# Hybrid decoder layer on 8 cores: other offsets for the order in which each engine takes the mixer's pieces

**Profiler page.** How to read it: one execution, slowest core, us unless ns; L and a number is a source line. 1 busy time by engine, 2 the same in 40 slices (tenths; PEclk the granted TensorE clock), 3 DMA queues, 4 the chain that set the end, 5 groups by cost and what they waited for, 6 DMA issues and landing times.

```text
span 1157.0 us, 28407 instructions; the slowest of 8 cores (1136.5 to 1157.0 us)
## 1 busy us (share of the span) xinstructions
PE 986.3 (85%) x11624; PEld 559.9 (48%) x11624; DVE 659.5 (57%) x1330; ACT 543.6 (47%) x1124; POOL 182.7 (16%) x247
## 2 busy tenths in 40 slices
PE   3678678789989888897668799899999999899996
PEld 2345456566656656565543344344444444344442
DVE  3843778899897878686554244233433344234444
ACT  3556757586867767674353223311123111323333
POOL 0311244434443423232000000000000000000000
PEclk9879899899989899898669989989999999899998
DMA  8832221221220121112554822210223022301111
GB/s 246 255 100 46 68 93 57 74 76 38 95 89 25 57 84 39 42 39 76 161 156 153 243 78 91 93 35 19 74 87 114 1 73 91 91 1 73 73 73 76
DMA packets 38315, 99.93 MB, mean 86 GB/s; under 512 B 5372, under 2 KB 15514, under 8 KB 38170
## 3 DMA queue, kind: packets, MB, share of 16 engines
q1 hardware_dynamic: 38186, 98.11, 26.8%
HBM read 78.71 MB, written 19.85 MB: 85 GB/s over the span
## 4 chain that ended last, share of the span: by engine, by line
PE 62%; DVE 11%; ACT 10%; DMA 8%; issue 7%; SPq 1%; POOL 0%; DVEq 0%; ACTq 0%
PE ps L1020 19%; PE ps L1008 17%; PE ps L1136 6%; PE ps L1316 4%; DMA stgm<-w_down 3%; PE ps L1093 3%; DMA stgw<-w_in 2%; DMA stgm<-w_up 2%; PE ps L1154 1%; PE ps L1217 1%; PE ps L1210 1%; PE ps L1229 1%; DMA wkv_p<-BHR 1%; DVE KKN L1437 1%; PE ps L1196 1%
## 5 line engine op out<-in xcount | busy, mean ns | idle before, releaser
L1020 PE MATMUL ps<-WDN,actT 128*128 128x512 bf16 (+1 forms) x1088 | 248.3, 389 | 10.5 <-DVE actT L1365 8.7
L1008 PE MATMUL ps<-H2T,WUP 128*128 128x512 bf16 x1024 | 238.8, 396 | 5.6 <-DVE H2T L1358 3.6
L1644 ACT ACTIVATE rl<-ps 128x512 bf16<-128x512 f32 (+1 forms) x160 | 80.0, 512 | 298.3 <-PE ps L1008 286.1
L1020 PEld LDWEIGHTS ps<-WDN,actT 128*128 128x128 bf16 (+1 forms) x1088 | 107.6, 99 | 146.3 <-DVE actT L1365 14.0
L1008 PEld LDWEIGHTS ps<-H2T,WUP 128*128 128x128 bf16 x1024 | 102.9, 101 | 137.8 <-issue 47.6
L1611 DVE SCALAR_TENSOR_TENSOR X<-ps,rs,X 128x512 f32<-128x512 f32 x128 | 94.3, 749 | 112.5 <-PE ps L1020 97.2
L1136 PE MATMUL ps<-hT,WIN 128*128 128x257 bf16 x896 | 131.3, 298 | 29.1 <-DVE WIN L1406 10.7
L1365 DVE TENSOR_TENSOR actT<-rl 128x512 bf16<-128x512 bf16 (+1 forms) x160 | 57.9, 373 | 161.8 <-ACT rl L1644 161.6
L1136 PEld LDWEIGHTS ps<-hT,WIN 128*128 128x128 bf16 x896 | 89.3, 106 | 59.9 <-issue 17.8
L1676 ACT ACTIVATE TMP<-ps,pder 128x256 f32<-128x256 f32 x112 | 53.4, 478 | 84.9 <-PE ps L1136 84.5
L1468 DVE TENSOR_TENSOR QB<-ps,QB 128x512 bf16<-128x512 f32 x80 | 54.7, 684 | 15.4 <-PE ps L1229 14.9
(11 more groups left out here) (253 smaller groups left out, 1676.6 us busy)
## 6 DMA issues: line engine op xcount, KB each, us to landing
stgm<-w_up SPq DMA_DIRECT2D x32, 512.0 KB, 3.6
stgm<-w_down SPq DMA_DIRECT2D x32, 512.0 KB, 4.1
stgw<-w_in SPq DMA_DIRECT2D x9, 1024.0 KB, 12.5
xin<-x SPq DMA_DIRECT2D x16, 512.0 KB, 5.4
xo<-x SPq DMA_DIRECT2D x16, 512.0 KB, 3.9
x<-xo SPq DMA_DIRECT2D x16, 512.0 KB, 3.0
X<-x SPq DMA_DIRECT2D x16, 512.0 KB, 7.7
y<-X SPq DMA_DIRECT2D x16, 512.0 KB, 2.6
```

The lines of the kernel that those rows point to most:

```text
L1008: o = pe.matmul(pb[:, 0:ncols], lhsT=WUP[fb % 2][:, c, fc * 128:(fc + 1) * 128], rhs=rhs, start=(c == 0), stop=(c == 7))
L1020: o = pe.matmul(pb[0:npart, :], lhsT=actT[:, fc, k * npart:(k + 1) * npart], rhs=WDN[fb % 2][:, fc, dh * 512:(dh + 1) * 512], start=(fc == ...
L1644: act.activation(out=rl[o % 2][:, 0:ncols], in_=PS[plan.bank(p)][:, 0:ncols], func=AF.Relu)._wait_ge(*PE_UP.at(o, "p")).then_inc(ACT_UP.se ...
```

**Timings so far.**

| | before |
|---|---|
| median of 3 runs | 1145.65 us |
| the profiled execution, slowest core | 1157.0 us |
| spans of the 8 cores in it | 1136.5 to 1157.0 us |
| TensorE busy | 986.3 us (85%) |
| VectorE busy | 659.5 us (57%) |
| ScalarE busy | 543.6 us (47%) |
| GpSimd busy | 182.7 us (16%) |
| chain that ended last | PE 62%, DVE 11%, ACT 10%, DMA 8%, issue 7% |

**Task.**

```python
h = rmsnorm(x, norm1_g)
proj = h @ w_in                                   # 1024 -> 512 (pooling) + 1792 (RWKV-7)
pool_out = ((window mean of proj[:512]) - proj[:512]) @ pool_w * pool_scale   # windows 2, 4, 8, 16
r, k, v, zw, za, zg = split(p + (prev(p) - p) * shift_mu)                     # p = proj[512:]
decay = exp(-exp(-softplus(-(w0 + tanh(zw) @ w_lora_up)) - 0.5))
a = sigmoid(a0 + za @ a_lora_up); g = sigmoid(zg) @ g_lora_up
kk = normalize(k * k_k); k = k * (1 + (a - 1) * k_a)
S_t = S_{t-1} * decay + (S_{t-1} @ -kk) (kk * a)^T + v k^T;  y_t = S_t @ r_t   # per head, 64 x 64 state
y = (groupnorm(y) + bonus) * g
x = x + concat(pool_out, y) @ w_out
x = x + relu(rmsnorm(x, norm2_g) @ w_up)^2 @ w_down
y = rmsnorm(x, norm_f_g)                          # outputs: y and the new states, for prompts and decode tokens
```

**Change tried.** The tables `SHIFT` and `LATER` get other numbers: nearly all offsets in `SHIFT` and in the tables of PE, DVE and ACT, and in that of POOL those of the first tiles' "pre", "kk", "amat", "band" and "cum" and some later kinds. `PLACE`, `in_order`, the instructions of each piece and the MLP's order stay. The diff is cut here to a few lines of each table; a table's other lines change in the same way.

```diff
--- before.py
+++ after.py
@@ -489,217 +489,221 @@
 
 
         SHIFT = {
-            ("amat", 0): -0.048,
-            ("band", 0): 0.082,
-            ("cum", 0): 0.04, ("cum", 1): -0.001, ("cum", 2): -0.083, ("cum", 3): 0.133,
...
-            ("fin", 0): -0.095,
...
-            ("h2", 0): -0.042, ("h2", 1): -0.354, ("h2", 2): -0.084, ("h2", 3): -0.423,
...
-            ("up", 0, 0, 0): 0.545, ("up", 0, 0, 1): 1.79, ("up", 0, 0, 2): -0.289, ("up", 0, 0, 3): 0.583, ("up", 0, 0, 4): -0.504, ("up", 0, 0, 5): -0.39, ("up", 0, 0, 6): 0.148, ("up", 0, 0, 7): 0.533,
-            ("w0", 0): 0.601, ("w0", 1): 0.379, ("w0", 2): 0.165, ("w0", 3): 0.25, ("w0", 4): -0.715, ("w0", 5): 0.037, ("w0", 6): -0.166, ("w0", 7): -0.197, ("w0", 8): -1.423, ("w0", 9): -1.156, ("w0", 10): -0.126, ("w0", 11): -0.125, ("w0", 12): 0.199, ("w0", 13): 1.205, ("w0", 14): 0.026, ("w0", 15): 0.105,
...
+            ("amat", 0): -0.042,
+            ("band", 0): 0.25,
+            ("cum", 0): -0.005, ("cum", 1): 0.019, ("cum", 2): 0.166, ("cum", 3): 0.111,
+            ("fin", 0): 3.897,
...
+            ("h2", 0): 1.321, ("h2", 1): -2.027, ("h2", 2): -0.429, ("h2", 3): 0.011,
...
+            ("up", 0, 0, 0): 11.771, ("up", 0, 0, 1): 17.512, ("up", 0, 0, 2): 4.433, ("up", 0, 0, 3): 7.42, ("up", 0, 0, 4): 11.751, ("up", 0, 0, 5): 16.127, ("up", 0, 0, 6): 11.048, ("up", 0, 0, 7): 22.304,
+            ("w0", 0): -2.342, ("w0", 1): 1.125, ("w0", 10): 0.608, ("w0", 11): 0.899, ("w0", 12): 1.663, ("w0", 13): 3.784, ("w0", 14): 8.837, ("w0", 15): -2.006, ("w0", 2): 1.138, ("w0", 3): 1.72, ("w0", 4): -0.807, ("w0", 5): -1.24, ("w0", 6): -1.868, ("w0", 7): 0.43, ("w0", 8): -1.691, ("w0", 9): -0.458,
...
-        LATER = {"PE": {
+        LATER = {
+            "PE": {
...
             "DVE": {
-                ("amat", 0): 0.063,
+                ("amat", 0): -0.041,
...
-                ("h2", 0): 0.346, ("h2", 1): 0.257, ("h2", 2): -0.31, ("h2", 3): 0.286,
+                ("h2", 0): 2.062, ("h2", 1): 1.465, ("h2", 2): 0.096, ("h2", 3): 1.852,
...
-                ("up", 0, 0, 0): -0.484, ("up", 0, 0, 1): 0.277, ("up", 0, 0, 2): 0.604, ("up", 0, 0, 3): -0.059, ("up", 0, 0, 4): 1.915, ("up", 0, 0, 5): 1.254, ("up", 0, 0, 6): 2.443, ("up", 0, 0, 7): 0.789,
-                ("w0", 0): -0.098, ("w0", 1): 0.604, ("w0", 2): -0.391, ("w0", 3): -0.166, ("w0", 4): -0.016, ("w0", 5): 0.249, ("w0", 6): -0.075, ("w0", 7): 0.479, ("w0", 8): 0.084, ("w0", 9): 0.226, ("w0", 10): -0.2, ("w0", 11): 0.492, ("w0", 12): -0.048, ("w0", 13): -0.327, ("w0", 14): 0.016, ("w0", 15): -0.105,
...
+                ("up", 0, 0, 0): -0.789, ("up", 0, 0, 1): 1.292, ("up", 0, 0, 2): 4.772, ("up", 0, 0, 3): 0.008, ("up", 0, 0, 4): 9.866, ("up", 0, 0, 5): 9.017, ("up", 0, 0, 6): 4.081, ("up", 0, 0, 7): -5.925,
+                ("w0", 0): 4.317, ("w0", 1): -0.455, ("w0", 10): -0.2, ("w0", 11): 0.492, ("w0", 12): -0.048, ("w0", 13): -0.327, ("w0", 14): 0.016, ("w0", 15): -0.105, ("w0", 2): -0.534, ("w0", 3): 1.337, ("w0", 4): 0.464, ("w0", 5): 8.931, ("w0", 6): 0.68, ("w0", 7): 3.416, ("w0", 8): 0.084, ("w0", 9): 0.226,
...
                 ("fin", 0): -0.18,
...
-                ("h2", 0): -0.23, ("h2", 1): -0.789, ("h2", 2): -0.303, ("h2", 3): -0.274,
+                ("h2", 0): -2.231, ("h2", 1): 0.769, ("h2", 2): 1.177, ("h2", 3): -0.264,
...
-                ("w0", 0): -0.255, ("w0", 1): 0.237, ("w0", 2): 0.181, ("w0", 3): 0.211, ("w0", 4): -0.399, ("w0", 5): 0.408, ("w0", 6): 0.165, ("w0", 7): 0.432, ("w0", 8): 0.393, ("w0", 9): -0.181, ("w0", 10): -0.088, ("w0", 11): 0.013, ("w0", 12): 0.298, ("w0", 13): 0.586, ("w0", 14): -0.342, ("w0", 15): 0.034,
...
+                ("w0", 0): -0.255, ("w0", 1): 0.237, ("w0", 10): -0.276, ("w0", 11): 0.098, ("w0", 12): -2.079, ("w0", 13): -0.802, ("w0", 14): 2.821, ("w0", 15): 1.41, ("w0", 2): 0.181, ("w0", 3): 0.211, ("w0", 4): -0.399, ("w0", 5): 0.408, ("w0", 6): 0.165, ("w0", 7): 0.432, ("w0", 8): -4.333, ("w0", 9): -8.329,
...
             "POOL": {
-                ("amat", 0): 0.119,
+                ("amat", 0): 0.18,
...
-                ("pre", 0): 0.082, ("pre", 1): -0.058, ("pre", 2): 0.527, ("pre", 3): 0.271,
+                ("pre", 0): -0.314, ("pre", 1): -0.266, ("pre", 2): -0.23, ("pre", 3): -0.177,
...
                 ("wl", 0): -0.147, ("wl", 1): -0.002,
                 ("wo", 0): 0.061, ("wo", 1): 0.29, ("wo", 2): -0.135, ("wo", 3): -0.264, ("wo", 4): -0.531, ("wo", 5): 0.717, ("wo", 6): -0.352, ("wo", 7): 0.228,
                 ("x", 0): 1.241, ("x", 1): 0.378,
-                ("xl", 0): -1.508, ("xl", 1): -0.733, ("xl", 2): 0.317, ("xl", 3): 0.429, ("xl", 4): 0.197, ("xl", 5): -0.011}}
+                ("xl", 0): -1.508, ("xl", 1): -0.733, ("xl", 2): 0.317, ("xl", 3): 0.429, ("xl", 4): 0.197, ("xl", 5): -0.011,
+            },
+        }
+
         def in_order(late):
 
             seq = sorted(PLACE, key=lambda p: PLACE[p] + SHIFT.get(shifted(p), 0.0) + late.get(shifted(p), 0.0))

```

More of the change, by code:

```diff
@@ new lines, in build_program @@
+            ("gbn", 0): 0.005,
+            ("gfin", 0): 0.087,
+            ("gsq", 0): 0.102,
+            ("gvar", 0): -0.057,
+            ("h2", 0): 1.321, ("h2", 1): -2.027, ("h2", 2): -0.429, ("h2", 3): 0.011,
+            ("kk", 0): 0.021, ("kk", 1): -0.051, ("kk", 2): 0.149, ("kk", 3): 0.183,
+            ("lora", 0): -0.134,
+            ("m", 0): 0.144, ("m", 1): -0.079,
+            ("mixp", 0): 0.77,
+            ("neu", 0): -0.011, ("neu", 1): -0.008, ("neu", 2): -0.064, ("neu", 3): 0.102, ("neu", 4): -0.091, ("neu", 5): 0.144,
@@ new lines, in build_program @@
+            ("norm", 0): 0.024, ("norm", 1): -0.246,
+            ("out", 0): 0.027,
+            ("plt", 0): 0.148,
+            ("pre", 0): 0.049, ("pre", 1): 0.157, ("pre", 2): 0.224, ("pre", 3): 0.076,
+            ("rs", 0): 11.398,
+            ("s_bh", 0): -0.48,
+            ("s_gn", 0): 0.307,
+            ("s_kk", 0): 0.097,
+            ("s_lora", 0): 0.457,
+            ("s_norm", 0): -0.109,
+            ("s_out", 0): 1.167,
+            ("s_pmix", 0): 3.043,
+            ("s_pool", 0): 0.344,
@@ new lines, in build_program @@
+            ("s_sig", 0): -0.364,
+            ("s_st1", 0): -1.336, ("s_st1", 1): 0.025, ("s_st1", 2): -0.106, ("s_st1", 3): 0.491, ("s_st1", 4): -0.512, ("s_st1", 5): -0.006, ("s_st1", 6): -0.747, ("s_st1", 7): 1.375,
+            ("s_st2", 0): 0.938, ("s_st2", 1): -0.046, ("s_st2", 2): -0.084, ("s_st2", 3): -0.37, ("s_st2", 4): 0.014, ("s_st2", 5): 0.486, ("s_st2", 6): 0.784, ("s_st2", 7): 0.804,
+            ("s_tok", 0): -0.137, ("s_tok", 1): -0.091, ("s_tok", 2): 0.216, ("s_tok", 3): -0.257, ("s_tok", 4): -0.384,
@@ L542, in build_program @@
+            ("s_tr", 0): 0.005,
+            ("s_yT", 0): 1.949,
+            ("s_z", 0): -0.042,
+            ("sa", 0): 0.118, ("sa", 1): -0.068,
+            ("sig", 0): 0.197, ("sig", 1): 0.336, ("sig", 2): 0.055, ("sig", 3): -0.055,
[10 rows of a table added]
+        }
+        LATER = {
+            "PE": {
+                ("amat", 0): 0.083,
+                ("band", 0): -0.089,
                 ("cum", 0): -1.551, ("cum", 1): 0.218, ("cum", 2): 0.999, ("cum", 3): 1.064,
[L543 to L544 removed]
@@ L547, in build_program @@
+                ("gbn", 0): 0.014,
                 ("gsq", 0): 3.069,
-                ("gvar", 0): -0.113,
-                ("h2", 0): -0.17, ("h2", 1): 0.341, ("h2", 2): 0.293, ("h2", 3): -0.365,
-                ("kk", 0): 0.086, ("kk", 1): 0.083, ("kk", 2): 0.151, ("kk", 3): 0.177,
+                ("gvar", 0): 0.041,
+                ("h2", 0): 0.618, ("h2", 1): 1.856, ("h2", 2): -0.373, ("h2", 3): 1.244,
+                ("kk", 0): 0.083, ("kk", 1): 0.151, ("kk", 2): 0.02, ("kk", 3): 0.036,
@@ L551, in build_program @@
                 ("lora", 0): -1.128,
[L552 to L555, removed]
-                ("out", 0): 0.004,
-                ("plt", 0): -0.075,
+                ("m", 0): 0.048, ("m", 1): 0.108,
+                ("mixp", 0): 0.105,
+                ("neu", 0): -0.071, ("neu", 1): 0.054, ("neu", 2): 0.058, ("neu", 3): 0.007, ("neu", 4): 0.15, ("neu", 5): 0.013,
@@ L558, in build_program @@
+                ("norm", 0): 0.209, ("norm", 1): 0.407,
+                ("out", 0): 0.039,
+                ("plt", 0): 0.114,
                 ("pre", 0): -0.187, ("pre", 1): 0.586, ("pre", 2): -1.567, ("pre", 3): -3.498,
@@ L560, in build_program @@
                 ("s_bh", 0): 0.802,
-                ("s_gn", 0): -0.392,
-                ("s_kk", 0): -1.069,
-                ("s_lora", 0): 0.024,
-                ("s_norm", 0): 0.008,
-                ("s_out", 0): -0.018,
-                ("s_pmix", 0): -0.118,
-                ("s_pool", 0): -0.008,
+                ("s_gn", 0): 0.883,
+                ("s_kk", 0): -6.922,
+                ("s_lora", 0): -0.064,
+                ("s_norm", 0): -0.889,
+                ("s_out", 0): 0.233,
@@ L568, in build_program @@
+                ("s_pmix", 0): 0.135,
```

(104 more changed lines are left out.)

32 lines of the change are left out of this document (12 added, 20 removed), and 60 rows, old and new, of tables (LATER, SHIFT).

**Estimate beforehand.** TensorE, busy for 85% of the span, was taken to bound the kernel. The terms summed as 1145.65 - 4 - 4 - 6 = 1131.65, so about 1132 us, 8 times in 10 between 1114 and 1149 us.

**After the run.** The kernel now needs 3.7% less time.

The kernel takes 1104.38 us (median of 4 runs, 1103.01 to 1106.18) against 1146.68 us before (four runs: the three of 1145.65 us and one more). The ratio is 0.9626, 95% interval 0.9601 to 0.965, so 42 us faster.

A forecast was written before the change was run, and what follows sets the result against it.

The forecast's parts named there:

- Where TensorE idles: First 600 us: the change can move only TensorE's idle time, 31.2, 23.0, 51.7 and 22.6 us in four stretches.
- the stretch up to 145 us: Start of the kernel: weight loads fill the DMA engines up to 58 us; a better order gains 4 us.
- The steady mixer, 4 us of 51.7: Steady mixer: TensorE's waits on VectorE and ScalarE are small, most offsets barely move; 4 us of 51.7 us idle gained.
- The end, 6 us: Mixer's end: later copies into WUP stand further back on VectorE, saving 6 us, about a third of its 19.3 us wait.
- The way to the other side: Steady mixer: engines' orders no longer fit, idle share 13% to 19%, adding 24 us, near 1169 us; slower by over 2%: 0.07.

**Why the prediction was wrong.**

The direction was right, the size was not: 1132 us with a range from 1114 to 1149 us was forecast, a gain of 14 us, and 1104.38 us was measured, a gain of 42.

The main cause of the outcome is that the new lists fit each other better, in the first tiles and above all in the steady mixer, so that TensorE waits less for VectorE and ScalarE. (The steady mixer is the stretch from the first product with WOUT to the last projection with WIN, in which the front, the recurrence and the output projection of different tiles run side by side.) On one core of about median time the stretch up to the first product with WOUT went from 175 to 155 us and the steady mixer from 355 to 330 us, TensorE's idle time in the latter from 47.1 to 30.7 us. With the old order up to the fourth update of the recurrence and the new one behind it, the kernel took 0.9828 of the time before, so the steady part alone is worth about 20 us (13 to 27). With the new order up to that update and the old one behind it, it took 0.9914, so the start alone is worth about 10; the change as a whole is worth more than the two (0.9626, some 13 us more). Six of these the old order behind the new start spent in the four updates behind the joint (72.9 for 66.9 us); the rest is not explained, and the interval of the steady part is as wide. Point by point:

- *Where TensorE idles.* The prediction took the idle time up to 600 us as what can be moved. The gain is largely there, but not all: TensorE's busy time fell too, by 8.6 us in the steady mixer, with matmuls that overlap more and are hardly shorter. Why is open.
- *"A better order can only put more work under the loads. I give the stretch up to 145 us 4 us."* The first half held: the loads still fill the stretch (the DMA engines are 0.86 busy up to 58 us), and the last copy of the projection's weights, into WIN, ends 2 us sooner in the median of the eight cores (60.1 for 62.2 us). The sum failed. From there to the first update of the state TensorE's idle time fell from 13.5 to 6.2 us, and by the first product with WOUT 20 us were won. The term was mis-sized about five-fold by the trace of the whole change, and by about 2.5 with the start alone.
- *The steady mixer, 4 us of 51.7 "since the offsets move by tenths of a slot or less".* This is the step that failed. The size of an offset does not tell how many pieces change places: a slot holds about 40 pieces there, so the median change of the 56 offsets in `SHIFT` that repeat from tile to tile, 0.06 of a slot, moves a piece past two or three others, and each engine's own table adds to it. In TensorE's list 589 of the 689 pieces have another piece ahead of them than before, in VectorE's 559. The pattern repeats with every pair of tiles. Idle time fell from 37.4 to 25.0 us in sixteen updates that took 255.4 us before and 240.4 us after. The term was about 20 us alone, 25 us in the whole. The largest single wait (8.4 us) was no measure either, for the idle time was a sum of many waits of a few us.
- *The end, 6 us, "the clearest gain".* It was no gain. VectorE's wait for the loads of WUP, the MLP's first weights, did fall, from 19.3 to 9.3 us, but with the new end alone the kernel took 1.0013 of the time before, and with the new order but the old end 1104.51 us, as with the change. The recurrence's end came 19 us sooner with the new end alone, and the first product with WDN 1.6 us sooner. The sixteen weight blocks of WUP and WDN pass one buffer one after another, copied by VectorE and then by ScalarE, and from the first copy to the last it is 93.4 us before and 95.1 us after. With the recurrence ahead of them, ScalarE waits 20.8 us for w_down among its copies. The prediction counted a wait taken from one engine, but it is a link of a chain of loads that the order left as long as it was.
- *The way to the other side,* engines' orders that no longer fit, is real as a mechanism, but the change as a whole lost nothing by one. With the sixteen decode state pieces alone put back to their old neighbours, the kernel took 1120.4 us instead of 1104.4, and the sixteen updates in which they run 256.6 us, for 255.4 us before the change and 240.4 us with it. With those pieces alone at their new neighbours in the old order it was 1.0051 of the time before.

What stays open: which of the prompt's own pieces, on which engine, carries the steady gain. The new list on one engine alone was not tried. What is shown is that the decode pieces and the prompt's pieces have to be placed together: either one without the other gives nothing in the stretch where both run (256.6 and 259 us for 255.4). Behind it, with the decode pieces at their old neighbours, the prompt's own order keeps its gain: the next six updates took 93.8 us before, 83.9 us with the change and 85.1 us so. A part of those ten us is work that stands elsewhere, as they hold 1,683 and 1,684 matmuls for 1,713.

**What to carry to other kernels.**

Where several in-order engines are 70 to 90% busy, many waits of a few us are one term: take the whole idle time of the steady period as what an order can draw on, not its largest wait (here 16 of 47 us of idle time went, and the busy time gave 9 more), and count changed neighbours, not the size of offsets. A piece that runs ahead in one engine's list does good only if its data are there in time on all others; so judge lists as a set, and expect halves of a change not to add up. When a wait on a chain of loads goes from one engine, take the length of the whole chain, with the engine that serves the rest of it, before counting the gain.
